# Later sums of squares, forget sums as three bf16 pieces, and mla's latents normed one stage earlier

### Which function is being tuned?

```python
def rmsnorm(x, gain):
    xf = x.astype(jnp.float32)
    y = xf * lax.rsqrt(jnp.mean(xf * xf, axis=-1, keepdims=True) + NORM_EPS)
    return (y * gain.astype(jnp.float32)).astype(x.dtype)
...
    # hybrid_mixer
    log_f = jax.nn.log_sigmoid(fox_f.astype(f32) + fox_b_f.astype(f32))
    fox_out = block_causal_attention(fox_q.reshape(fox_shape), fox_k.reshape(fox_shape),
                                     fox_v.reshape(fox_shape), FOX_HEAD_DIM ** -0.5,
                                     jnp.cumsum(log_f, axis=1))
...
    q = (rmsnorm(mla_cq, mla_q_norm) @ mla_w_uq).reshape(b, s, MLA_HEADS, MLA_QK_DIM)
    q_nope, q_rope = jnp.split(q, [MLA_NOPE_DIM], axis=-1)
    kv = (rmsnorm(mla_ckv, mla_kv_norm) @ mla_w_ukv).reshape(b, s, MLA_HEADS, MLA_NOPE_DIM + MLA_V_DIM)
...
    # block_causal_attention, with log_decay_cum = c
        logits = jnp.einsum('bhqd,bkhd->bhqk', q_blk, k).astype(jnp.float32) * scale
        logits = logits + args[2][..., :, None] - c[:, :, None, :]
```

### Which lines change?

In the dense blocks GpSimd leaves out its last addition, and TensorE sums both rows of its total with one more product per sum. The sum is put half a group later (within the second group or pair, or the third where two norms meet), the project stage has five raw groups instead of four, and weight halves are made further ahead in the ffn. In fox the forget sums are cut into three bf16 pieces that lie in rows 0, 32 and 64 of one tile, and one bf16 product adds them; the squares, roots and normed values of mla's latents are made in fox, the last two of these steps beside the attention units 10 to 14. Mla starts with the query products, in two halves of four heads.

```diff
@@ -545,12 +545,12 @@
             need("squares", b + 1)
-            link(nc.gpsimd.tensor_tensor(flat(self.total), flat(first if b == 1 else self.total),
-                                         flat(self.two(self.wide, b)), ALU.add))
-        say(self.halved(nc, self.total), "totalled")
-
-    def halved(self, nc, total):
-        return nc.gpsimd.tensor_tensor(total[:, 0, :], total[:, 0, :], total[:, 1, :], ALU.add)
+            ins = nc.gpsimd.tensor_tensor(flat(self.total), flat(first if b == 1 else self.total),
+                                          flat(self.two(self.wide, b)), ALU.add)
+            if b == 3:
+                say(ins, "totalled")
+            else:
+                link(ins)
 
@@ -559,8 +559,10 @@
         self.free_bank(pe)
-        pe.matmul(self.mem.ps[:, self.bank, 0:T], self.mem.c("ones"), self.total[:, 0, :],
-                  start=True, stop=True).then_inc(self.sig("square_sums"), 1)
+        for n in range(2):
+            mm = pe.matmul(self.mem.ps[:, self.bank, 0:T], self.mem.c("ones"), self.total[:, n, :],
+                           start=(n == 0), stop=(n == 1))
+        mm.then_inc(self.sig("square_sums"), 1)
 
@@ -665,9 +667,11 @@
             link(total("plain_squares", self.plain_total, self.plain, b))
-            link(total("squares", self.total, self.wide, b))
-        link(self.halved(nc, self.plain_total))
-        say(self.halved(nc, self.total), "totalled")
+            ins = total("squares", self.total, self.wide, b)
+            if b == 3:
+                say(ins, "totalled")
+            else:
+                link(ins)
 
@@ -676,8 +680,9 @@
                 (T, self.mem.c("ones"), self.plain_total, True, True)):
-            mm = pe.matmul(self.mem.ps[:, self.bank, at:at + T], ones, total[:, 0, :],
-                           start=first, stop=last)
+            for n in range(2):
+                mm = pe.matmul(self.mem.ps[:, self.bank, at:at + T], ones, total[:, n, :],
+                               start=(first and n == 0), stop=(last and n == 1))
         mm.then_inc(self.sig("square_sums"), 1)
@@ -703,19 +708,24 @@
 
-RAW_GROUPS = 4
+RAW_GROUPS = 5
 RAW_PAIRS = 5
...
 
+def jobs_of(group):
+    return {t[0] for t in group}
+
+
 def project_stage(nc, mem, sig, stream, groups, first, gain, ready, bank, loaded, beside, ahead,
-                  lows_ahead=0, order="before", sum_behind=0, const_in=None, in_banks=True):
+                  lows_ahead=0, order="before", const_in=None, in_banks=True):
 
...
     norm = RawStart(mem, sig, gain, ready, bank, raw_high, raw_low, in_banks)
-    BANK_OF = [(0, 1, 3, 4)[i] if i < 4 else i % 2 for i in range(len(groups))]
+    BANK_OF = [(0, 1, 3, 4, 5)[i] if i < RAW_GROUPS else i % 2 for i in range(len(groups))]
+    first_normed = min(jobs_of(groups[RAW_GROUPS])) - first
     jobs = sorted({t[0] for grp in groups for t in grp})
@@ -767,8 +777,8 @@
                 leave(n - 2)
-            if n in (3, 4):
-                for b in (2 * n - 6, 2 * n - 5):
+            if n in (first_normed - 1, first_normed):
+                for b in (0, 1) if n < first_normed else (2, 3):
                     norm.low(dve, nc, b)
@@ -794,9 +804,9 @@
                     stream.high(act, nc, sig, split_up_to)
-            if i in (1, 2):
-                norm.high(act, nc, 2 * i - 2)
-                norm.high(act, nc, 2 * i - 1)
+            if i in (2, 3):
+                norm.high(act, nc, 2 * i - 4)
+                norm.high(act, nc, 2 * i - 3)
             if i < RAW_GROUPS or beside.keep is None and i == RAW_GROUPS:
@@ -834,6 +844,11 @@
 
+        def sum_squares():
+            if const_in is not None:
+                pe.wait_ge(const_in, 16)
+            norm.sum(pe)
+
         seen = 0
@@ -845,6 +860,8 @@
             for k, n in order:
+                if i == 1 and (k, n) == (0, 1):
+                    sum_squares()
                 g, c0, m, part, tile = grp[n]
@@ -855,10 +872,8 @@
             mm.then_inc(sig("tiles_done"), 1)
-            if i == sum_behind:
-                if const_in is not None:
-                    pe.wait_ge(const_in, 16)
-                norm.sum(pe)
+            if i == 1 and len(grp) == 1:
+                sum_squares()
             for step in beside.tensor.get(i, ()):
@@ -1168,6 +1183,8 @@
     LAG = 2 if conv else 1
+    sum_pair = 1 if first_gain is None else 2
+    early_lows = sum_pair + 3
     hidden = mem.proj[:, 0:PAIRS, :].bitcast(F16)
...
@@ -1269,7 +1286,8 @@
                                          ALU.mult))
-        low(dve, 2)
+        for n in range(2, early_lows):
+            low(dve, n)
         norm.invert(dve, nc)
@@ -1306,7 +1324,8 @@
                     pair_out(j)
-                    low(dve, j + 3)
+                    if j + 3 >= early_lows:
+                        low(dve, j + 3)
                 if conv:
@@ -1368,6 +1387,8 @@
             for k, n in order:
+                if j == sum_pair and (k, n) == (0, 1):
+                    norm.sum(pe)
                 if j == 0 and n == 0:
@@ -1377,8 +1398,6 @@
             mm.then_inc(sig("tiles_done"), 1)
-            if j == (0 if first_gain is None else 2):
-                norm.sum(pe)
         if first_gain is not None:
@@ -2412,7 +2431,7 @@
 
-    def vector(self, dve, nc, sig, link, say, lows):
+    def vector(self, dve, nc, sig, link, say, lows, beside={}):
         V = nc.vector
@@ -2430,6 +2449,8 @@
                 self.gates.low(dve, nc, sig, lows[i])
+            for step in beside.get(i, ()):
+                step()
 
@@ -2708,6 +2729,11 @@
     ps, par = mem.ps, mem.par
+    PIECES = 2 * 32 + HEADS
+    pieces, middle = (cut(T // 2).bitcast(BF16) for _ in range(2))
+    pick = cut(HEADS // 2).bitcast(BF16)
+    sq, rstd = cut(3, T), cut(2, T)
+    c_all = mem.proj[:, X_CQ:X_CKV + 1, :]
     f = mem.proj[0:HEADS, X_F, :]
@@ -2716,8 +2742,8 @@
     def add_bias(pe, o, h, n):
-        pe.matmul(o[:, 0:P * (n + 1)], mem.c("ident")[0:HEADS, h:h + 1].to_broadcast([HEADS, P]),
-                  c8[:, 0:P * (n + 1)], start=False, stop=False)
+        pe.matmul(o[:, 0:P * (n + 1)], pick[0:PIECES, h:h + 1].to_broadcast([PIECES, P]),
+                  pieces[0:PIECES, 0:P * (n + 1)], start=False, stop=False)
         return pe.matmul(o[:, n * P:(n + 1) * P], mem.c16("ident"), mem.c16("cbias"),
@@ -2736,16 +2762,46 @@
                 "f_size")
+            say(V.tensor_tensor(sq, c_all, c_all, ALU.mult), "squares")
             need("values_turned", 1)
...
             link(V.tensor_tensor_scan(c8, mem.c("ones", T)[0:HEADS, :], logf, 0.0, ALU.mult, ALU.add))
-            say(V.tensor_scalar(c8, c8, -float(HD ** 0.5), None, ALU.mult), "forget_sums")
+            link(V.tensor_scalar(c8, c8, -float(HD ** 0.5), None, ALU.mult))
+            need("pieces_cleared", 1)
+            first, ident16 = pieces[0:HEADS, :], mem.c16("ident")[0:PIECES, :]
+            link(V.tensor_copy(first, c8))
+            link(V.tensor_tensor(logf, c8, first, ALU.subtract))
+            link(V.tensor_copy(middle[0:HEADS, :], logf))
+            link(V.tensor_copy(pieces[32:32 + HEADS, :], logf))
+            link(V.tensor_tensor(logf, logf, middle[0:HEADS, :], ALU.subtract))
+            link(V.tensor_copy(pieces[64:64 + HEADS, :], logf))
+            link(V.tensor_tensor(pick[0:PIECES, :], ident16[:, 0:HEADS], ident16[:, 32:32 + HEADS],
+                                 ALU.add))
+            say(V.tensor_tensor(pick[0:PIECES, :], pick[0:PIECES, :], ident16[:, 64:64 + HEADS],
+                                ALU.add), "forget_pieces")
+            need("square_sums", 1)
+            link(V.tensor_scalar(rstd[:, 0, :], ps[:, 3, 0:T], 1.0 / 256, EPS, ALU.mult, ALU.add))
+            say(V.tensor_scalar(rstd[:, 1, :], ps[:, 3, T:2 * T], 1.0 / 128, EPS, ALU.mult, ALU.add),
+                "mean_squares")
             gates.low(dve, nc, sig, 0)
             gates.low(dve, nc, sig, 1)
-            att.vector(dve, nc, sig, link, say, {4: 2, 7: 3})
+
+            def invert(i):
+                need("roots", 1)
+                link(V.reciprocal(rstd[:, i, :], rstd[:, i, :]))
+
+            def latent(i):
+                g = C2["q_norm"] + i
+                link(V.scalar_tensor_tensor(out=c_all[:, i, :], in0=c_all[:, i, :],
+                                            scalar=par[:, g:g + 1], in1=rstd[:, i // 2, :],
+                                            op0=ALU.mult, op1=ALU.mult))
+
+            att.vector(dve, nc, sig, link, say, {4: 2, 7: 3},
+                       {10: [lambda: invert(0)], 11: [lambda: invert(1)],
+                        12: [lambda: latent(0)], 13: [lambda: latent(1)], 14: [lambda: latent(2)]})
             att.out_of_psum(dve, nc, sig, link, mem.y[:, 0:4, :])
@@ -2756,11 +2812,17 @@
             gates.high(act, nc, sig, 1)
+            need("mean_squares", 1)
+            say(nc.scalar.activation(rstd, rstd, ACT.Sqrt), "roots")
             att.scalar(act, nc, sig, say)
...
             gates.sync(sp, sig)
+
```

(71 more changed lines are left out.)

### What does the profiler show before the change?

How to read it: one execution, slowest core, us unless ns; L and a number is a source line. 1 busy time by engine, 2 the same in 40 slices (tenths; PEclk the granted TensorE clock), 3 DMA queues, 4 the chain that set the end, 5 groups by cost and what they waited for, 6 DMA issues and landing times. The chain is left out here.

```text
span 2883.3 us, 57301 instructions
## 1 busy us (share of the span) xinstructions
PE 2586.2 (90%) x24684; PEld 2200.7 (76%) x24684; DVE 1911.6 (66%) x2544; ACT 1361.9 (47%) x1933; POOL 454.0 (16%) x320
## 2 busy tenths in 40 slices
PE   6988689999987789989988997899999898978999
PEld 5877568888876578878877764788888777746888
DVE  7758768957667689757584434777575745446774
ACT  5624256656333267554463233654544542326543
POOL 2020002110110002134111100034152111000340
PEclk9999889999998899999998987999999989979999
DMA  5312134554202145645431121355555321203553
GB/s 226 118 56 78 59 117 177 206 198 174 91 31 88 59 169 183 224 175 204 178 140 68 53 74 44 132 207 203 199 201 191 136 79 61 88 28 121 203 204 119
DMA packets 54828, 386.52 MB, mean 134 GB/s; under 512 B 6704, under 2 KB 7344, under 8 KB 8496
## 3 DMA queue, kind: packets, MB, share of 16 engines
q1 hardware_dynamic: 54576, 382.86, 36.5%
HBM read 381.79 MB, written 1.05 MB: 133 GB/s over the span
## 5 line engine op out<-in xcount | busy, mean ns | idle before, releaser
L342 PE MATMUL banks<-normed_high,weights_high 128*128 128x256 f16 (+2 forms) x3696 | 1030.1, 279 | 52.1 <-DVE weights_low L328 28.5
L343 PE MATMUL banks<-normed_low,weights_high 128*128 128x256 f16 (+2 forms) x3696 | 1029.0, 278 | 0.0
L344 PE MATMUL banks<-normed_high,weights_low 128*128 128x256 f16 (+2 forms) x3696 | 1027.7, 278 | 0.0
L328 DVE SCALAR_TENSOR_TENSOR weights_low<-weight_ring,weights_high 128x2048 f16<-128x2048 f32 x336 | 773.6, 2305 | 355.9 <-ACT weights_high L322 338.4
L322 ACT ACTIVATE weights_high<-weight_ring 128x2048 f16<-128x2048 f32 x306 | 581.0, 1900 | 434.2 <-PE banks L344 419.9
L342 PE MATMUL banks<-projected,weights_high 128*128 128x256 f16 x1696 | 465.3, 274 | 29.3 <-DVE projected L353 29.3
L343 PE MATMUL banks<-projected,weights_high 128*128 128x256 f16 x1696 | 465.4, 274 | 0.0
L344 PE MATMUL banks<-projected,weights_low 128*128 128x256 f16 x1696 | 465.2, 274 | 0.0
L342 PEld LDWEIGHTS banks<-normed_high,weights_high 128*128 128x128 f16 (+2 forms) x3696 | 370.3, 100 | 121.2 <-issue 26.9
L344 PEld LDWEIGHTS banks<-normed_high,weights_low 128*128 128x128 f16 (+2 forms) x3696 | 369.2, 100 | 49.8
L343 PEld LDWEIGHTS banks<-normed_low,weights_high 128*128 128x128 f16 (+2 forms) x3696 | 368.8, 100 | 49.9 <-issue 1.6
(11 more groups left out here) (443 smaller groups left out, 3281.0 us busy)
## 6 DMA issues: line engine op xcount, KB each, us to landing
weight_ring<-w SPq DMA_DIRECT2D x356, 1024.0 KB, 4.8
small_weights<-small SPq DMA_DIRECT2D x2, 1280.0 KB, 7.9
constants<-const SPq DMA_DIRECT2D x1, 1440.0 KB, 16.4
weight_ring<-w SPq DMA_DIRECT2D x2, 640.0 KB, 3.8
residual<-xt SPq DMA_DIRECT2D x1, 1024.0 KB, 5.0
small_weights<-small SPq DMA_DIRECT2D x2, 512.0 KB, 9.8
out<-residual SPq DMA_DIRECT2D x4, 256.0 KB, 2.5
constants<-const SPq DMA_DIRECT2D x1, 257.0 KB, 7.4
```

The lines of the kernel that those rows point to most:

```text
L328: nc.vector.scalar_tensor_tensor(out=self.part(self.mem.w_low, g), in0=self.part(self.mem.ring, g), scalar=W_SCALE, in1=self.part(self.mem ...
L342: pe.matmul(out, w_high, high, start=start, stop=False, skip_group_check=skip)
L343: pe.matmul(out, w_high, low, start=False, stop=False, skip_group_check=skip)
L344: return pe.matmul(out, w_low, high, start=False, stop=stop, skip_group_check=skip)
```

### How long did it take before?

| | |
|---|---|
| median of 3 runs | 2879.14 us |
| profiled execution | 2885.42 us, span 2883.3 us |
| TensorE matmul busy | 2586.2 us (90%) |
| TensorE weight load busy | 2200.7 us (76%) |
| VectorE busy | 1911.6 us (66%) |
| ScalarE busy | 1361.9 us (47%) |
| GpSimd busy | 454.0 us (16%) |
| mean granted TensorE clock | 0.944 |

### Faster or slower?

Change in run time: -1.7%.

Before, the kernel takes 2879.02 us (median of 4 runs, 2877.21 to 2881.3); with the change 2832.46 us (median of 4, 2825.1 to 2833.88). The ratio is 0.9832, with a 95% interval of 0.9817 to 0.9848: 46.6 us less, against 44 us forecast. The changed kernel was timed once more later, beside the single parts, and gave 2825.46 us against 2882.45 us, a ratio of 0.9806 (0.9787 to 0.9824). Its eight runs stand at two levels, four at 2825.1 to 2825.8 us and four at 2831.2 to 2834.1 us, so that its two medians differ by 7 us.

The account below looks back on a forecast made before the run. TensorE, busy for 90% of the span, was taken to set the pace, so its waits were counted. Savings of 32 us in mla, 0 in fox and 12 in the sums made 44 us, so 2835 us, range 2820 to 2852 us.

Parts of the forecast that it names:

- Mla's opening: Start of mla in two layers: waits removed and clock won back, together about 16 us a layer, 32 us in all.
- the 10.8 us ahead of the query products: Mla, from VectorE's start on the squares to the first query product: 10.8 us go in each of two layers.
- The clock's share: Mla, after the waits: granted clock was 0.50 and 0.68 of full; a fed TensorE may win back 2 to 3 us.
- The halves: Mla's queries in two halves: hide the 2.0 us copy wait and shrink the rotation wait by about a microsecond.
- Fox, forecast at no net change: Fox: the cheaper bias product pays for the squares, pieces and reciprocals moved or added there; net about zero.
- the saving of the single bf16 pass: Fox's bias product, two passes of 532 ns: one bf16 pass saves about 0.3 us in long units, some 5 us over 16.
- The reciprocals and scalings in the late units: Fox's late attention units: two reciprocals of about 1.7 us each enter and may cost 1 us.
- The sums of squares: Sums of squares: a removed wait less added passes, plus fewer later waits for a bank, 12 us off.
- The 23.4 us wait: TensorE waits for GpSimd's last addition in 8 places; one addition less and later sums should remove some 20 us.
- The additional passes: Sums of squares: a second two-pass product per sum costs about 0.9 us, about 10 us in all.
- a fifth raw group: Sums of squares: should remove part of TensorE's later waits for a bank; no separate size given.

### Why the total was right and its parts were not

The forecast was 2835 us, from 32 us in mla, nothing in fox and 12 us in the sums; the kernel took 2832.46 us, and 2825.46 us when it was timed again. The main cause of the gain is that mla no longer starts with a chain of squares, sums, roots, reciprocals and scalings for which TensorE stood idle, and that TensorE's clock, low behind that chain, stays high. Of the 60 us between the traces of before and after, 36.6 us lie in mla's two openings, 10.7 us in fox and 13 us in all else. Made in fox alone, on the kernel before, the latents took the kernel from 2882.45 to 2861.87 us, 20.6 us less; the bf16 pieces alone gave 17.4 us, the later sums 10.9 us and the opening in halves 9.6 us.

- **Mla's opening, forecast at 16 us a layer.** The mechanism was right: the 10.8 us ahead of the query products go in each layer, TensorE having stood idle for 8.7 of them, and the opening up to the key products fell from 36.6 to 18.3 us. The clock's share was mis-sized, forecast at 2 to 3 us a layer. From the first query to the first key product the stretch fell by 7.5 us: 3.2 us were waits (2.0 us for the copy, and 2.05 us for the rotated queries cut to 0.87 us), and 4.3 us were matmul time, TensorE busy for 17.34 instead of 21.64 us with the same products. The 16 rotation products alone fell from 7.07 to 3.62 us. Before, the granted clock over that stretch was 0.78, a mix of 1.2 and 2.4 GHz behind a wait of 7.7 us; it was 1.00 with the latents moved alone. The Trainium skill, "TensorE: Matmul & The Clock Gate", under "Part 1: The HAM clock gate", says that "the default state is throttled, and activity releases the throttle"; the trace agrees, the low stretch following the idle one and the clock being 1.00 when the idle one is gone. That holds for this stretch of mla, not for the end of fox (see below). And how much the clock takes isn't fixed: with the sums alone changed, and so mla and its waits as before, the rotation took 3.69 us in the first layer and 7.07 us in the second. So of the 4.3 us a layer up to 3.4 us can come and go without any change of mla.

- **The halves.** They were to hide a wait of 2.0 us and shorten another by 1 us in each layer, 6 us. Alone they gave 9.6 us, for their rotation also ran at full clock, behind a wait of 7.4 us for the latents. Taken out of the changed kernel they cost nothing clear (2827.4 us against 2832.46 and 2825.46 us), though the 2 us wait came back: with the latents ready the clock stayed full behind it. In these traces the low clock of the rotation was gone when either the long wait or the 2 us one was, so halves and latents win back part of the same time.

- **Fox, forecast at no net change.** This is the step that failed. Its opening grew by 3.46 us a layer, as forecast 3.5. But the saving of the single bf16 pass was put at 5 us over 16 units, and fox became 5.5 us shorter in spite of the moved work; with the pieces alone it became 11.4 us shorter, and the kernel 17.4 us faster. The product's own time fell by 7 us, from 11.3 to 4.2 us, and the unchanged products of the units ran at a granted clock of 0.91 instead of 0.80. Before, the last 13.3 us of fox ran at a clock of 0.50 in both layers, and in the first the clock fell from 1.00 at 1717 to 1720 us, over 0.61, to 0.50 behind 1724 us while TensorE was busy without a gap (18.0 of 18.0 us from 1706 us on). With the pieces alone it was 1.00 there in both. So this low stretch, unlike the one in mla, doesn't follow an idle one. The forecast priced the columns and left the clock of all that stands around them at its old level. What lowers the clock there isn't shown: with the fp32 product put back in the changed kernel it was 1.00 in the first layer's last 13.3 us and 0.62 in the second's.

- **The reciprocals and scalings in the late units, forecast at 1 us.** That was too low once the units are short. With the latents put back into mla, fox took 58.7 us instead of 64.2, so they and the squares cost 5.5 us there; with the fp32 product they cost 0.5 us (70.2 against 69.7 us). Only 0.8 us of the 5.5 us are idle time of TensorE in the units, and 0.6 us lie ahead of the first score. The other 4.1 us are the same products at a lower clock: the last 13.3 us of fox ran at 1.00 without the moved work and at 0.74 with it (0.62 in the second layer). Why the clock falls there isn't shown.

- **The sums of squares, forecast at 12 us.** Near in total, 10.9 us alone, but not in its terms. The 23.4 us wait went, where some 20 us were forecast. The additional passes were put at 10 us and cost about 5 us (an estimate: the four passes of a sum take 0.87 us of the stream, the two of before 0.43 us). In exchange came 8.7 us of waits that the forecast put at nothing, 4.2 us for an inverse in the rwkv opening (3.9 to 8.1 us) and 4.5 us for normed halves (0.8 to 5.3 us). That a fifth raw group would free the bank earlier hardly showed (5.7 us of waits after 7.3). The 10.9 us are themselves unsure, as one run of the four took 2863.49 us where the other three took 2871.4 to 2871.8 us. On top of the other three parts the sums gave less: the changed kernel with the sums of before took 2832.89 us, 0.4 us over the first median of the changed kernel and 7.4 us over the second.

- **The sum.** Fox and mla were forecast at 32 us together, and the changed kernel with the sums of before gave 46.8 us (2879.72 to 2832.89 us); the sums were forecast at 12 us, and with them the time fell by a further 0.4 or 7.4 us. The forecast of 44 us came out because the one was too low and the other too high, which is luck in the total. The four parts alone add up to 58.5 us, and together they give 46.6 or 57.0 us; the three in fox and mla alone add up to 47.6 us, and together they give 46.8 us. So the gap appears where the sums join the rest, as far as intervals of some 4 us to either side of each gain allow. What is not settled is how much of it is overlap and how much is the level at which the changed kernel happens to run (2825 or 2833 us), which traces put down to the clock in the first mixer, 0.99 or 0.95, where no work differs between the two runs: with the new sums the second mixer starts at 252.2 to 252.6 us or at 259.9 to 260.1 us, with the old ones at 255.2 to 258.0 us.

The clock is about 26 us of the 60 us between the two traces, as an estimate: 2883.3 us at a mean clock of 0.944 have 323 us at half rate (twice 0.056 of the span), 2823.1 us at 0.952 have 271 us, and half of the 52 us is 26. The same page of the Trainium skill, under "Terms", puts the loss at the throttled time times the share of pulses left out, which is that half; the rotation products agree, 7.07 us at half rate and 3.62 us at full. It is rough, as TensorE also waits in some of that time, in which a low clock costs nothing.

### What carries over to other kernels?

When TensorE stands idle for several microseconds at a stage's head, price the stretch behind it too: run its matmuls' durations against those of the same shape at full clock, for that difference can go with the wait (7.07 to 3.62 us here). Do the same in every stage whose work the change touches: look at its granted clock by stretches before pricing columns. Moving such a chain into a neighbour was cheap where TensorE was busy throughout and its clock low anyway (0.5 us here) and dear where the neighbour had just been brought to full clock (5.5 us). When taking parts out of a change seems to show that none of them matters, put each alone on the old kernel, and time the full change again beside them.

### What did the runs show that was not expected?

The same program ran at 2825 or 2833 us, by the granted clock of one mixer (0.99 or 0.95 from 120 to 252 us). The single-part run with the latents shortened both layers' fox and opening by 16.2 us each (from fox's first transpose to the first key product 106.3 to 90.1 us in both), 32 us in all, but the kernel by 20.6 us only; its mean clock of 0.945 was hardly above the 0.944 of before although it was higher in both stages, so that time at half rate must have turned up in others. And a wait of 2 us did not cost the clock with the latents ready (3.69 us for the rotation behind it), where one of 2 us after the long wait of before was followed by products at half speed (7.07 us), though not in every layer of every run: with the same two waits the rotation also took 3.69 us once.
